# The order of a few small stages, and of the state copies between DRAM buffers, in a two-layer decode and prompt step

## The edit

Every edit is to the order of events or of issues; no operation is added or taken away, except that the output projection of layer 1 is no longer begun by an event of its own.

- Even layer, gaps 12 and 14: `settle` of a gated chunk stands behind the unit's events in place of ahead of its scores (in gaps 13 and 15 nothing moves).
- Odd layer, gap 5: two `prep` events and the first `fold` stand ahead of the projection rows in place of behind them.
- Odd layer: `second_prompt` 1 stands ahead of its gap's unit events (it stood behind `probs` 17), and `turn_new` and `turn` of branch C stand in their dealt place, ahead of `output` 18, `probs` 19 and `scores` 20, `turn_new` first (they stood behind `scores` 20).
- End of the odd layer: `open_out` is gone, `out_rows` 0 makes all 8 products in one, and the turns of the other two tiles follow it side by side.
- Copies: other loads are followed by a copy.

```diff
--- before.py
+++ after.py
@@ -256,8 +256,8 @@
         order += ahead[1:]
         settled = [("settle", 0, i, t)] if i in GATED[0] else []
         settled += [("gate", 0, i)] if settled and t else []
-        units_at(order, gap, starts, preps.get(gap, []) + settled)
-        order += ahead[:1] if gap in (13, 15) else []
+        units_at(order, gap, starts, preps.get(gap, []) + (settled if gap in (13, 15) else []))
+        order += settled if gap not in (13, 15) else ahead[:1]
         if gap in tops:
             order.append(("top_prompt", tops[gap]))
         order += gaps.get(gap, [])
@@ -335,12 +335,11 @@
                 order += [("open", 1, 0, 0, 6), ("turn_x", 1, 1), ("xn", 1, 2)]
             if gap == 1:
                 order += [("xn", 1, 1), ("open", 1, 0, 1, 6), ("turn_x", 1, 2)]
-            ahead = [("prep", 1, k) for k in preps.get(gap, ())] + ([("fold", 0, 0)] if gap == 5 else [])
-            order += ahead if gap != 5 else []
+            order += [("prep", 1, k) for k in preps.get(gap, ())]
+            order += [("fold", 0, 0)] if gap == 5 else []
             if not t and i - 1 in GATED[1]:
                 order.append(("gated", 1, i - 1))
             order.append(("rows", 1, i, t))
-            order += ahead if gap == 5 else []
             if t and i:
                 order.append(("decode_rows", 1, i))
         elif gap == 2 * LAST[1] + 2:
@@ -362,15 +361,11 @@
             order.append(("gate", 1, i))
         decode(order, dec, late)
     assert not dec and order[-2:] == [("probs", 29), ("output", 29)]
-    for event, mate in ((("second_prompt", 1), ("probs", 17)), (("turn_new", "c"), ("scores", 20)),
-                        (("turn", "c"), ("turn_new", "c"))):
-        order.remove(event)
-        order.insert(order.index(mate) + 1, event)
     order.remove(("soft", "w"))
     order.insert(order.index(("rows", 1, 10, 0)), ("soft", "w"))
     order[-2:] = [("mixed", 1, 0), ("probs", 29), ("turn_mix", 1, 0), ("output", 29)]
-    order += [("mixed", 1, 1), ("mixed", 1, 2), ("open_out", 1, 0, 0, 6), ("turn_mix", 1, 1), ("out_rows", 1, 0, 0),
-              ("taken", 1, 0), ("turn_mix", 1, 2), ("out_rows", 1, 1, 0), ("norm_y", 1, 0), ("out_rows", 1, 0, 1), ("taken", 1, 1),
+    order += [("mixed", 1, 1), ("mixed", 1, 2), ("out_rows", 1, 0, 0), ("taken", 1, 0), ("turn_mix", 1, 1),
+              ("turn_mix", 1, 2), ("out_rows", 1, 1, 0), ("norm_y", 1, 0), ("out_rows", 1, 0, 1), ("taken", 1, 1),
               ("out_decode_rows", 1, 0), ("out_decode_rows", 1, 1), ("norm_y", 1, 2), ("out_rows", 1, 1, 1),
               ("norm_y", 1, 1)]
     return order
@@ -823,8 +818,8 @@
                          moved("d_k1", 512) + moved("d_v1", 512), moved("c_win_k", 128) + moved("c_win_v", 128)):
             MOVES += group
 
-        MOVED_AFTER = dict(ak=1, ck=1, cv=1, wv=3, ak0_0=0, ak0_1=0, rows0_3=2, rows1_2=4, av7_1=3, bv_1=3, bv_3=4, w1p0_2=1,
-                           w1p1_0=1, w1p1_2=1, w1p1_3=1, ck1_1=2, dk0_0=2, dk0_1=2, dk2_0=2, dv0_0=2, dv0_1=2, dv1_1=1)
+        MOVED_AFTER = dict(ak=1, ck=1, cv=1, dk=1, wk=1, wv=2, ak0_0=0, ak0_1=0, rows0_3=1, idxk1=2, rows1_2=4, av7_1=3,
+                           bv_1=3, bv_3=4, w1p0_2=1, w1p1_0=1, w1p1_2=1, ck1_1=2, dk0_0=2, dk0_1=2, dk2_0=2, dv0_0=2, dv0_1=1)
 
         def stream(eng, name, parts):
             slot, before = place[name]
```

## The computation

```python
def even_layer(x, ...):                       # layer 0
    z = rmsnorm(x, pre_w) @ w_in              # (tokens, 1024) @ (1024, 3652)
    oa = diff_attention(qa, ka_all, va_all, pos, lam, lam_init)
    ob = dsa_attention(qb, qi, wi, ki_all, fetch_k, fetch_v, pos)     # top-256 keys of an indexer
    mix = concatenate([oa * silu(ga), ob * silu(gb)])
    return x + rmsnorm(mix @ w_out, post_w), (ka, va, kb, vb, ki)

def odd_layer(x, ...):                        # layer 1
    parts = split_cols(rmsnorm(x, pre_w) @ w_in, ODD_SPLITS)          # 6924 columns
    # C: compressed blocks, selected blocks and a window, weighted by sigmoid gates
    oc = nsa_attention(qc, gl, kc_all, vc_all, ..., cmp_pos, cmp_w1, cmp_w2)
    # D: three dilated windows (128, 1), (512, 4), (2048, 16), joined by their log sums
    od = dilated_attention(qd, kd_all, vd_all, pos0s, pos)
    mix = concatenate([oc * silu(gc), od * silu(gd)])
    return x + rmsnorm(mix @ w_out, post_w), new_state

def compress(rows, pos_emb, w1, w2):          # blocks of 32 rows, stride 16
    hid = gelu(einsum('bnrd,rdh->bnh', rows[:, idx] + pos_emb, w1))
    return hid @ w2, idx[:, -1]
```

## Baseline

| what | value |
| --- | --- |
| median of 3 runs | 772.89 us (770.13 to 773.52) |
| the profiled execution's own time | 772.89 us |
| its span in the profile | 771.1 us |
| TensorE busy | 708.8 us (92%) |
| VectorE busy | 410.2 us (53%) |
| ScalarE busy | 220.8 us (29%) |
| GpSimd busy | 164.0 us (21%) |
| granted TensorE clock, mean | 0.977 of full speed |
| moved by DMA | 213.09 MB, mean 276 GB/s |

### Its profile

One profiled execution on the slowest core, in us unless ns is written; L12 is line 12 of the kernel. 1 busy time (PEld: TensorE's weight loads), 2 busy tenths in 40 slices (PEclk: granted clock), 3 DMA queues, 4 the chain that ended last, 5 costly groups with the idle time before them and its releaser, 6 DMA issues.

```text
span 771.1 us, 12528 instructions
## 1 busy us (share of the span) xinstructions
PE 708.8 (92%) x4785; PEld 382.7 (50%) x4785; DVE 410.2 (53%) x1052; ACT 220.8 (29%) x620; POOL 164.0 (21%) x202
## 2 busy tenths in 40 slices
PE   6989999898999899998999997999799999799896
PEld 4556445444554334334644753655465555464543
DVE  2223989899967974534434342553655862221313
ACT  6244032224213300005152522222421143322322
POOL 0624311021330245421211132512121111011000
PEclk9999999999999999999999999999989999999999
DMA  8697788769894878897897397888656959857901
GB/s 308 213 334 287 307 297 309 296 225 388 309 368 149 317 229 277 335 384 276 298 310 255 125 378 289 289 353 308 264 194 246 399 161 395 296 171 275 349 31 57
DMA packets 67827, 213.09 MB, mean 276 GB/s; under 512 B 5056, under 2 KB 28784, under 8 KB 61880
## 3 DMA queue, kind: packets, MB, share of 16 engines
q0 software_dynamic: 20320, 142.55, 49.9%
q1 hardware_dynamic: 47288, 69.64, 26.2%
q10 hardware_dynamic: 160, 0.11, 0.1%
HBM read 206.24 MB, written 64.68 MB: 351 GB/s over the span
## 4 chain that ended last, share of the span: by engine, by line
PE 53%; DVE 20%; DMA 15%; ACT 6%; issue 4%; POOL 2%; DVEq 0%; SPq 0%; ACTq 0%
PE psum L950 24%; PE psum L1016 9%; DMA ring<-in_w_in_odd 8%; DVE SA L2443 4%; PE psum L961 4%; PE psum L880 4%; DMA ring<-in_cache_a_v,index_a 3%; DVE ring L2440 2%; PE psum L1105 2%; PE psum L931 2%; PE psum L1338 2%; PE psum L1071 2%; DVE PD L2440 1%; DMA PD<-in_cache_a_k,index_a 1%; DMA ring<-in_cache_c_cmp_k,index 1%
## 5 line engine op out<-in xcount | busy, mean ns | idle before, releaser
L950 PE MATMUL psum<-ring,XB 128*128 128x512 f32 (+3 forms) x748 | 324.3, 587 | 8.0 <-DMA ring<-in_w_in_odd 6.8
L950 PEld LDWEIGHTS psum<-ring,XB 128*128 128x128 f32 x748 | 142.1, 195 | 161.7 <-issue 150.1
L1016 PE MATMUL psum<-Z,ring 128*128 128x512 f32 x256 | 116.9, 603 | 1.3 <-issue 1.0
L1016 PEld LDWEIGHTS psum<-Z,ring 128*128 128x128 f32 x256 | 46.9, 191 | 62.0 <-issue 61.8
L1572 ACT ACTIVATE Z<-psum,stat 128x512 f32<-128x512 f32 (+3 forms) x38 | 24.1, 635 | 164.3 <-PE psum L950 163.1
L1911 DVE TENSOR_TENSOR RT<-Z,const 128x128 f32<-128x128 f32 (+6 forms) x43 | 11.5, 267 | 98.0 <-ACT Z L1572 86.5
L1736 ACT ACTIVATE SM<-SM,stat 128x128 f32<-128x128 f32 (+4 forms) x56 | 26.9, 480 | 83.3 <-DVE stat L2100 82.2
L961 PEld LDWEIGHTS psum<-ring,XB 128*8 128x8 f32 x1664 | 41.0, 90 | 16.4 <-issue 15.0
L961 PE MATMUL psum<-ring,XB 128*8 128x128 f32 (+3 forms) x1664 | 47.6, 267 | 0.0
L931 PE MATMUL psum<-ring,XB 128*128 128x512 f32 (+1 forms) x84 | 37.8, 600 | 2.2 <-DMA ring<-in_w_in_even 1.5
L1594 ACT COPY Z<-psum 8x128 f32<-8x128 f32 (+3 forms) x104 | 26.2, 252 | 27.5 <-PE psum L961 22.9
(11 more groups left out here) (382 smaller groups left out, 897.7 us busy)
## 6 DMA issues: line engine op xcount, KB each, us to landing
ring<-in_w_in_odd SPq DMA_DIRECT2D x9, 2048.0 KB, 16.2
ring<-in_w_in_even SPq DMA_DIRECT2D x6, 2048.0 KB, 12.1
ring<-in_cmp_w SPq DMA_DIRECT2D x4, 2048.0 KB, 16.1
ring<-in_w_in_odd SPq DMA_DIRECT2D x8, 1024.0 KB, 13.3
out_s_d_k<-in_state_d_k POOLq DMA_DIRECT2D x8, 1022.0 KB, 9.3
out_s_d_v<-in_state_d_v POOLq DMA_DIRECT2D x8, 1022.0 KB, 11.8
Z<-in_cmp_w POOLq DMA_DIRECT2D x5, 1024.0 KB, 7.7
ring<-in_state_d_v POOLq DMA_DIRECT2D x5, 1024.0 KB, 8.3
```

Of the source, the lines that this page charges most:

```text
L950: last = mm(out[:, 0:n], xT[:, k, t * 128:(t + 1) * 128], w[:, k * n:(k + 1) * n], start=k == 0, stop=k == KT - 1)
L1016: last = mm(out[:, h * 512:(h + 1) * 512], w[:, (r % 16) * CH + h * 128:(r % 16) * CH + h * 128 + 128], rowsT[:, at:at + 512], start=r == ...
```

## Forecast, written ahead of the run

The prediction took the kernel as bound by TensorE, busy for 92% of the span, with only its waits to gain or lose. Terms: -3.9 - 0.8 + 0.5 + 0.8 + 1.0 = -2.4 us, so 770.5 us, range 765.5 to 777.0.

## Measured

The edit cost 0.53% of the run time.

The kernel after takes 773.83 us (median of 22 runs, 769.76 to 777.53) against 770.75 us (22 runs, 767.27 to 779.26) before. The ratio is 1.0053, with a 95% interval of 1.0036 to 1.0072: about 4 us slower by the ratio and 3.1 us by the two medians, where 2.4 us faster than the earlier 772.89 us was forecast. The profiled execution after took 781.19 us, 7.4 us over its kernel's median (the one before 2.1 us over its own), so its stages show where time goes, and the sizes of the net effects are taken from the timed runs.

A forecast was written before the change was run, and what follows sets the result against it.

The forecast's parts named there:

- The turns of the probabilities: Odd layer, branch C's cached attention: ScalarE writes probabilities during the next projection, saving 3.87 us wait (-3.9) and another at 547.41 (-0.8).
- Gap 5: Odd layer: the prompt fold now precedes a projection and needs its weights some 4 us earlier, +0.5 us.
- The end of the odd layer: Without the opened output projection, the two last turns stand side by side; the second waits for a ScalarE copy, about +0.8.
- The list of copies: GpSimd queue: copies shift; two projections that waited 3.22 and 3.60 us for weights may lose some of the gain, +1.0.
- the copies shift by one or two at a time: GpSimd queue: step behind the +1.0 us allowed for the moved copies of state and the waits for weights.
- The strongest other side: Copies behind keys of branches D and win slow odd-layer weights; both weight waits double (+6.8), about 777 us; slower: chance 0.20.
- Settle events and second prompt product: Even layer's two moved settle events: 0; compressor's second prompt product passes its 1.83 us wait on to the unit's output product: 0.

## Afterwards

### Why the prediction was wrong

The forecast was 770.5 us, 2.4 us faster; the kernel became about 4 us slower (ratio 1.0053, 1.0036 to 1.0072). The 773.83 us lie inside the range of 765.5 to 777, but on the other side. The main cause of the outcome: one part of the change gains about 6 us, and three others cost more than that together. With the turns of branch C's probabilities moved alone the kernel took 764.55 against 769.86 us (0.9917). With the rest of the change kept, but the end of the odd layer, gap 5 and the list of copies as before, it took 763.05 against 769.77 us (0.9914). So these three cost 1.4%, some 10.7 us, and turned the gain into a loss; the forecast had put them at 0.5 + 0.8 + 1.0 = 2.3 us.

- **The turns of the probabilities, put at -3.9 and -0.8 us: right in mechanism, and too small.** VectorE's softmax was long done, and ScalarE's 16 writes could run under the projection. The waits of 3.87 and 0.83 us went, and a wait of 1.65 us for a small copy of ScalarE came, which the prediction left out. That is 3.05 us less of waiting, yet the stage fell by 5.9 us. The other 2.9 us, for which the sum had no term, came from the granted clock, which was no longer low behind the long wait: it was 0.85 on average from 560 to 575 us before, and 32 products of branch C's values took 1.94 us behind the wait and 1.08 without it. The gain stayed to the end.
- **Gap 5, put at +0.5 us: the mechanism was not seen, and it cost 3.** The prediction asked only whether the fold's weights had landed. They had. What holds TensorE is ScalarE: its copies out of the turn banks stand in its program behind 16 small copies (3.30 us) and a table load of 1.28 us, and came 1.74 and 0.63 us late, and the projection rows that used to cover this now stood behind. The stage took 16.80 us in place of 13.75. With gap 5 alone put back, the kernel after went from 1.0053 to 1.0016 of before (0.9980 to 1.0051), about 2.8 us.
- **The end of the odd layer, put at +0.8 us: right mechanism, mis-sized.** The second of two turns side by side did wait for ScalarE's copies, but for 1.67 us, because ScalarE stood in the order with the squares of the output rows and a wait for VectorE ahead of those copies. Alone the edit measured 1.0037 (1.0000 to 1.0074), and put back in the kernel after it returned 0.28%: 2 to 3 us, of which 2.0 are seen in the stretch itself.
- **The list of copies, put at +1.0 us: the step "the copies shift by one or two at a time" failed.** With the list alone changed, one copy lies behind each of four loads of keys at 573 to 582 us (3.5 MB more in all, by the kernel's list), the DMA engines are full for 30 us, and a load of 2 MB of weights that was issued at 576.54, between them, took 30.34 us, so that TensorE waited 8.05 us for it (8.56 in the kernel after) at about 605 us; without copies among the keys the same load, issued at 577.15, was there when TensorE came to it at 599.42. Two copies put ahead of branch A's first rows held VectorE for 3.2 us at 79 us, and TensorE's stage from 85 us on took 4.1 us longer. Against this the two old waits for weights (3.22 and 3.60 us) vanished. The balance of the list alone was 1.0033 (0.9997 to 1.0069). With only the two early copies, and all later ones one load earlier, it was 0.9973: both old waits gone and no new one. So the costly part is the copies put among the keys, about 4.6 us by the difference of these two, whose intervals (0.9939 to 1.0007 for the second) just overlap.
- **The strongest other side, each weight wait doubled to make 777 us:** it named the right copies, those behind the keys of D and of the window, but not the form. No wait doubled; two went and a third one (8.56 us), longer than both together, came at another projection.
- **Settle events and second prompt product, put at 0: nothing in the runs speaks against it.** The second prompt product's wait of 1.83 us became one of 1.65 us of the next output product for VectorE's copy out of the compressor's bank, and in the even layer two new waits of 1.5 us of the decode projections stand against shorter ones of the turns. Together they did not move the time by more than the intervals (0.9914 with them, 0.9917 without, each to 0.35% or so).

As single ratios the parts make -0.83, +0.37 (end), +0.33 (copies) and +0.37% (gap 5), +0.24% in sum, where +0.53% was measured. Each has an interval of about 0.35% to either side, so the difference lies within them. Whether the list costs more beside the moved turns than alone was not tried and stays open: of the 1.39% that the three parts cost together, 0.28 and 0.37% for the end and for gap 5, each put back alone in the kernel after, leave 0.7% for the list, twice the 0.33% that it measured alone.

The Trainium skill, in "DMA: Bandwidth & Descriptors", section "Queues, rings and completion order", says that each DMA engine takes packets in turn from the queue rows that have work. The trace agrees as far as it goes: weights issued by SyncE, while GpSimd's queue held keys and copies, took 30.34 us against a median of 13.2 us, at a DMA share of 0.99 to 1.07 from 575 to 605 us. The turns of single packets stand in no row here.

### What to carry to other kernels

Before moving work ahead of a long product, ask not only whether its input is there but what the engine that empties its banks has to do first in its own order: here a projection of 4 to 7 us hid ScalarE's backlog, and without it TensorE paid 3 us at one place and 2 at another. In these runs copies from one DRAM buffer to another cost time where they were issued just ahead of a load that an engine waits for (3.5 MB of them ahead of and around a weight load, 1.3 MB ahead of gathered rows), and moving them by one load elsewhere took two waits for weights away; so look at the DMA share of the stretch, and at the next load that someone needs, before choosing the place. And where a change has several parts, price them one by one: here a real gain of 6 us lay inside a loss of 4.

### What the runs showed of the hardware that was not expected

The granted clock adds to a wait, but not always. In the kernel after, the 7.9 us behind the wait of 1.67 us at the end ran at a mean granted clock of 0.78, which makes part of the stretch run at the lower of the two levels (1.2 in place of 2.4 GHz), and the 32 products took 15.70 us in place of 14.00. In the kernel with the end changed alone the same wait was followed by full clock and 14.00 us. The other way round, in the kernel after with gap 5 put back, a projection behind a wait of 1.64 us took 10.12 us at a granted clock of 0.70, where it took 7.11 us behind the same wait in four other kernels with the turns moved. So one profile does not tell what the clock will add to a short wait. The Trainium skill, in "TensorE: Matmul & The Clock Gate", section "Part 1: The HAM clock gate", says that the gate has these two states and that its records never held a value between them; the window's 0.78 is then a mean of both.

Copies of the same number and bytes, issued in other places, moved TensorE's waits for weights from 471 and 669 us to 605, far from the first place where the lists differ (49 us, one copy in place of two).
